# Attention rows scaled on VectorE and turned by a transposing transfer into the mixer's input, instead of by unit-matrix products on TensorE

## The chip, the cores and the metric

The kernel runs on 8 cores of one Trainium2 chip, in two dies of four. Every core executes the same program on its own data: one sample sequence of 1024 tokens and two prompt sequences of 256 tokens, 1536 tokens in all. The cores exchange nothing. The metric is the device time of the slowest core, in microseconds.

## The reference

One layer: modulated RMS norm, input projection, four Fourier heads and six heads of differential attention, output projection with a gated residual, then a convolutional gated feed-forward part. The change sits between the attention output and the output projection:

```python
s = einsum('bhqcd,bhkcd->bhcqk', q, k) * scale      # c = 0, 1: two score maps
p = softmax(s); a = p[:, :, 0] - lam * p[:, :, 1]
o = einsum('bhqk,bhkd->bhqd', a, v)                 # 128 channels per head
o = rmsnorm(o, subg) * (1.0 - lam_init)             # subg: one factor per channel
mix = concatenate([fourier_mix(xf), o], -1) @ w_out
x = x + gate1 * mix
```

A query row of o is divided by its own root mean square, and each of its 128 channels is multiplied with subg * (1 - lam_init).

## The kernel before

**Tiling.** Attention works on 18 groups of 512 query rows: six sample heads with their first 512 rows (query offset 0) alternate with six prompt heads (groups 0 to 11), then come the six sample heads with the other 512 rows (groups 12 to 17). A sample group meets 12 key tiles of 128, a prompt group 2; together 156 units. TensorE's program runs in steps. In step t it multiplies keys with queries of unit t (L710 and L711, one product for each score map, into PSUM banks 0 to 3 in two pairs), ScalarE takes the exponential of both maps in one instruction (L1023, 1024 columns), and two steps later or more TensorE multiplies it with the values (L731, eight products of 129 columns, banks 4 to 6; column 129 gives the softmax sum). Steps without a value unit, and steps with two, occur where groups meet.

**Finishing a group.** VectorE copies banks 4 to 6 out (L1226 to L1230), inverts the sums, and combines the two maps into rows `w_r` (L1243, four instructions). GpSimd squares them (L1492), VectorE sums the squares (L1249), ScalarE makes the reciprocal root (L992, L994), and VectorE in `scaled` forms `tsc` (L1257) and multiplies the rows with it into the bf16 tile `on_r` (L1259). Rows are queries there, but the output projection contracts over channels, so `transposes` (L688) multiplies each of four 128x128 pieces with the unit matrix `ident` into bank 7, and `to_mix` (L1264) evicts bank 7 into `mixT`, multiplying with the channel factor `sgs`, which lies on partitions there. Semaphores: `f_on` rows ready, `f_tr` products done, `f_ok` group in `mixT`.

**Bank 7** has other users: 16 quarters of the modulation products (L661), the output projection of the prompt block, eight columns of eight products, each cut into three parts for three steps (`out_proj`, L671), and a sum of squares (L680). `bank7_free` makes each user wait for the eviction of the one before it in `b7_users`. All of them are placed into steps by arithmetic ahead of the program: `tr_step` (11 or more steps after a group ends), `op_parts`, `ss_parts`. VectorE's work is sorted by `fin_order`, a list of keys made of these steps; it is an order only, VectorE runs through it as fast as its waits allow. The normalisation of the prompt block (`norm2_chunk`, L1295 and L1298, eight chunks "h2") is in it too.

**After attention** TensorE runs the output projection of sample block 0 (`out_proj_unit(1, m)`, L778, eight columns m; its inputs are the groups up to 10) with the products of group 17 after column 5, then of block 1, which waits until all 18 groups are in `mixT`. Behind these come three early feed-forward slices of the prompt block, and the feed-forward part from 435 us on. GpSimd issues weight loads; it waits for `f_ok` of all groups before the loads of slices 3 to 8. SP issues the transfers without a conversion: constants at the start, the stores of new keys and values, the output at the end. Between the last key store (199.9 us) and the first output store (655.8 us) SP issues nothing.

## Time and profile before

| | |
|---|---|
| median of 3 runs | 766.84 us (766.23 to 767.02) |
| the profiled execution, its own time | 768.1 us |
| its span, slowest core (core 2) | 767.1 us |
| shortest span (core 3) | 761.2 us |
| TensorE busy | 692.0 us, 90% |
| VectorE, ScalarE, GpSimd busy | 380.6, 356.6, 135.3 us |
| attention | about 199 to 386 us |
| feed-forward | from 435 us |

A busy figure counts the time in which an engine executes; matmuls overlap, so a busy TensorE is not one at its peak. Idle time of an engine matters only where somebody waits for it. "Granted clock" is the share of TensorE's full speed that the chip allowed.

### The profile page before, as it was taken

The page shows a single profiled execution, that of the slowest core. Times are in us where ns is not written, and L with a number is a line of the kernel's source. Part 1 is how long each engine was busy: PE and PEld are TensorE (multiplying, and loading weights), DVE is VectorE, ACT ScalarE, POOL GpSimd, SP SyncE. Part 2 cuts the span into 40 slices and gives each one's busy share as a digit, 9 for nine tenths or more (in the row PEclk, how much of TensorE's full clock was granted, in tenths as well). Part 3 has the DMA queues.
Part 4 walks back from the last instruction along what each step waited for, and adds up shares of the span by engine and source line. Part 5 has one row for each costly group of instructions (what it writes and reads, how often), then busy time and mean ns, then how long its engine had stood idle before and what let it go on. Part 6 is the DMA issues. An engine that isn't in the chain of part 4 may idle for free.

```text
span 767.1 us, 13221 instructions; the slowest of 8 cores (761.2 to 767.1 us)
## 1 busy us (share of the span) xinstructions
PE 692.0 (90%) x4522; PEld 344.1 (45%) x4522; DVE 380.6 (50%) x676; ACT 356.6 (46%) x466; POOL 135.3 (18%) x184
## 2 busy tenths in 40 slices
PE   1439789999898998999799999999999999999998
PEld 0114344454466665555444444444444444444443
DVE  0342635565467767444676755555555555211111
ACT  2327645455798899888724533333333323000000
POOL 6001625355322213010013001110011000000000
PEclk9999999999999999999989999999999999999999
DMA  8999812912396619500009903223333122311111
GB/s 232 160 202 212 173 42 57 205 47 107 65 159 101 110 26 185 120 3 1 1 1 162 155 0 56 45 40 55 55 56 56 29 47 38 79 66 58 52 61 55
DMA packets 29600, 64.64 MB, mean 84 GB/s; under 512 B 5344, under 2 KB 12896, under 8 KB 28384
## 3 DMA queue, kind: packets, MB, share of 16 engines
q0 software_dynamic: 20640, 50.34, 36.5%
q1 hardware_dynamic: 8896, 13.46, 5.1%
q8 instruction: 39, 0.64, 0.4%
q14 instruction: 25, 0.20, 0.1%
HBM read 93.15 MB, written 9.44 MB: 134 GB/s over the span
## 4 chain that ended last, share of the span: by engine, by line
PE 73%; DVE 7%; ACT 6%; issue 5%; DMA 5%; POOL 1%; DVEq 0%; ACTq 0%; POOLq 0%
PE ps_all L867 15%; PE ps_all L818 14%; PE ps_all L829 14%; PE ps_all L515 8%; PE ps_all L731 7%; DMA arena<-w_ada 5%; PE ps_all L710 4%; ACT arena L1023 4%; PE ps_all L615 3%; PE ps_all L778 3%; PE ps_all L671 2%; DVE arena L1295 2%; PE ps_all L613 1%; DVE arena L1243 1%; PE ps_all L524 1%
## 5 line engine op out<-in xcount | busy, mean ns | idle before, releaser
L1023 ACT ACTIVATE arena<-ps_all 128x1024 bf16<-128x1024 f32 x156 | 151.3, 1025 | 18.9 <-PE ps_all L711 18.3
L867 PE MATMUL ps_all<-arena 128*128 128x512 bf16 x528 | 114.1, 379 | 0.0
L829 PE MATMUL ps_all<-arena 128*128 128x512 bf16 x504 | 112.4, 379 | 0.8 <-DVE arena L1366 0.8
L818 PE MATMUL ps_all<-arena 128*128 128x512 bf16 x504 | 112.4, 379 | 0.7 <-DVE arena L1308 0.7
L731 PE MATMUL ps_all<-arena 128*128 128x129 bf16 x1248 | 96.9, 223 | 2.2 <-ACT arena L1023 2.1
L731 PEld LDWEIGHTS ps_all<-arena 128*128 128x128 bf16 x1248 | 72.3, 99 | 34.2 <-issue 33.7
L515 PE MATMUL ps_all<-arena 128*128 128x512 bf16 x336 | 83.2, 394 | 4.0 <-DVE arena L1129 4.0
L867 PEld LDWEIGHTS ps_all<-arena 128*128 128x128 bf16 x528 | 51.6, 98 | 62.4 <-issue 0.3
L829 PEld LDWEIGHTS ps_all<-arena 128*128 128x128 bf16 x504 | 49.2, 98 | 60.5 <-issue 1.2
L818 PEld LDWEIGHTS ps_all<-arena 128*128 128x128 bf16 x504 | 49.2, 98 | 60.4 <-issue 1.2
L1076 ACT ACTIVATE arena<-arena 128x1536 f32<-128x1536 f32 (+1 forms) x22 | 31.3, 1424 | 84.4 <-DVE arena L1369 75.6
L710 PE MATMUL ps_all<-arena 64*128 64x512 bf16 (+1 forms) x168 | 60.1, 370 | 6.5 <-ACT arena L1023 5.4
L1380 DVE SCALAR_TENSOR_TENSOR arena<-ps_all,mods,arena 128x512 f32<-128x512 f32 x24 | 18.0, 751 | 93.6 <-PE ps_all L867 93.6
L711 PE MATMUL ps_all<-arena 64*128 64x512 bf16 (+1 forms) x168 | 60.6, 373 | 0.0
L1373 DVE TENSOR_TENSOR arena<-arena,ps_all 128x512 bf16<-128x512 f32 x63 | 39.6, 683 | 37.2 <-ACT arena L1076 37.2
L1362 DVE SCALAR_TENSOR_TENSOR arena<-ps_all,vec,arena 128x1023 f32<-128x1023 f32 x22 | 28.2, 1282 | 58.6 <-ACT arena L1073 55.9
L515 PEld LDWEIGHTS ps_all<-arena 128*128 128x128 bf16 x336 | 33.3, 101 | 45.1 <-issue 10.9
L1068 ACT ACTIVATE arena<-ps_all,vec 128x1024 f32<-128x1024 f32 x22 | 26.5, 1202 | 48.5 <-PE ps_all L818 48.5
L1165 DVE SCALAR_TENSOR_TENSOR arena<-ps_all,vec,arena 128x512 f32<-128x512 f32 (+1 forms) x36 | 26.9, 747 | 41.0 <-ACT arena L937 41.0
L1498 POOL DMA_DIRECT2D arena<-w_gate x19 | 10.4, 547 | 162.8 <-PE ps_all L829 153.4
L1492 POOL TENSOR_TENSOR arena<-arena 128x512 f32<-128x512 f32 x18 | 19.0, 1056 | 107.9 <-DVE arena L1243 107.9
L928 ACT ACTIVATE arena<-ps_all 128x512 bf16<-128x512 f32 x36 | 21.4, 596 | 35.7 <-PE ps_all L515 35.4
(156 smaller groups left out, 808.1 us busy)
## 6 DMA issues: line engine op xcount, KB each, us to landing
arena<-w_ada POOLq DMA_DIRECT2D x24, 512.0 KB, 7.6
arena<-xT POOLq DMA_DIRECT2D x3, 2048.0 KB, 10.6
yT<-arena SPq DMA_DIRECT2D x24, 256.0 KB, 2.0
arena<-w_gate POOLq DMA_DIRECT2D x22, 256.0 KB, 3.9
arena<-w_up POOLq DMA_DIRECT2D x22, 256.0 KB, 5.2
arena<-w_down POOLq DMA_DIRECT2D x8, 704.0 KB, 7.7
arena<-xT POOLq DMA_DIRECT2D x8, 512.0 KB, 35.6
arena<-w_in POOLq DMA_DIRECT2D x3, 1024.0 KB, 33.7
```

The source lines that it names most:

```text
L515: ins = h.matmul(bank(pj_banks[u % 4]), win_slots[g][:, k, mc * 128:(mc + 1) * 128], hT[:, k, b * 512:(b + 1) * 512], start=(k == 0), stop ...
L710: h.matmul(bank(pr[0], n, c0), kt[0:64, :], q[0:64, :], start=True, stop=True)
L711: ins = h.matmul(bank(pr[1], n, c0), kt[64:128, :], q[64:128, :], start=True, stop=True)
L731: ins = h.matmul(o_region(r), E[:, r // 4, qb * 128:(qb + 1) * 128], v_tile(g, ti, qb), start=first and r % 3 == 0, stop=last, skip_group_ ...
L818: ins = h.matmul(bank(ffn_bank(f, b)), wg(f)[:, k, :], hT[:, k, b * 512:(b + 1) * 512], start=(k == 0), stop=(k == 7))
L829: ins = h.matmul(bank(ffn_bank(f, 3 + b)), wu(f)[:, k, :], hT[:, k, b * 512:(b + 1) * 512], start=(k == 0), stop=(k == 7))
L867: ins = h.matmul(bank(down_bank(j)), wd[d_][:, f, :], uT[:, f, b * 512:(b + 1) * 512], start=(f == 0), stop=(f == NFC - 1))
L1023: h.activation(out=E.rearrange("p c n -> p (c n)"), in_=ps_all[:, pr[0] * 512: pr[0] * 512 + 1024], func=AF.Exp, scale=0.125).then_inc(e_o ...
L1076: h.activation(out=t1[:, 0:cols], in_=t1[:, 0:cols], func=AF.Silu).then_inc(si_ok, 1)
L1165: h.scalar_tensor_tensor(out=dst, in0=src_, scalar=gcol, in1=ln_r[v % 2], op0=ALU.mult, op1=ALU.mult).then_inc(qn_ok, 1)
L1362: h.scalar_tensor_tensor(out=t1[:, 1:1024], in0=gs[:, 0:1023], scalar=w0, in1=t1[:, 1:1024], op0=ALU.mult, op1=ALU.add).then_inc(cv_ok, 1)
L1373: h.tensor_tensor(out=uT[:, f, b * 512:(b + 1) * 512], in0=t1[:, b * 512:(b + 1) * 512], in1=bank(ffn_bank(f, 3 + b)), op=ALU.mult).then_i ...
```

## The change

The channel factor comes in as a row, spread over all partitions by one more transfer on SP's queue at the start (`sgr`, 128x128 float), and is multiplied with 1 - LAM_INIT once on VectorE. `scaled` becomes four instructions that multiply the rows with `tsc` and with `sgr` in one go. A transposing transfer on SP's queue, one for each group, turns `on_r` into `mixT`. The unit-matrix products, the evictions, the constant `ident` and the bank-7 uses of both are gone; `f_ok` becomes two semaphores, for even and odd groups, that the transfers raise by 16. VectorE waits for the transfer of group g-2 before it overwrites `on_r`.

```diff
+        sgr = sb("sgr", [128, 128])
-        LN_AFTER, TR_AFTER = 8, 11
+        LN_AFTER, MIX_AFTER = 8, 15
-        g, t = p_last + 1, tr_step[p_last] + 2
-        while g < NG - 1 or len(op_parts) < 9:
+        t = end_step[p_last] + MIX_AFTER
+        while len(op_parts) < 9:
...
+            def mixed_ready(g):
+                h.wait_ge(f_ok[0], 16 * (g // 2 + 1))
+                if g > 0:
+                    h.wait_ge(f_ok[1], 16 * ((g + 1) // 2))
...
-                    h.wait_ge(f_ok, p_last + 1)
+                    mixed_ready(p_last)
...
-            def transposes(g):
-                h.wait_ge(f_on, g + 1)
-                bank7_free(("tr", g))
-                for qb in range(4):
-                    ins = h.matmul(bank(7, 128, qb * 128), on_r[g % 2][:, qb, :], ident, start=True, stop=True)
-                ins.then_inc(f_tr, 1)
...
+            h.wait_ge(d_sg, 16)
+            h.tensor_scalar(out=sgr[:], in0=sgr[:], scalar1=1.0 - LAM_INIT, scalar2=None, op0=ALU.mult).then_inc(sg_ok, 1)
...
-                h.tensor_tensor(out=on_r[s_], in0=w_r[s_], in1=tsc[s_].unsqueeze(2).to_broadcast([128, 4, 128]), op=ALU.mult).then_inc(f_on, 1)
-            def to_mix(g):
-                kind, hh, q0 = groups[g]
-                h.wait_ge(f_tr, g + 1)
-                h.tensor_scalar(out=mixT[:, 2 + hh, q0:q0 + 512], in0=bank(7), scalar1=sgs, scalar2=None, op0=ALU.mult).then_inc(f_ok, 1)
+                if g >= 2:
+                    h.wait_ge(f_ok[s_], 16 * (g // 2))
+                for qb in range(4):
+                    h.scalar_tensor_tensor(out=on_r[s_][:, qb, :], in0=w_r[s_][:, qb, :], scalar=tsc[s_][:, qb:qb + 1], in1=sgr[:],
+                                           op0=ALU.mult, op1=ALU.mult).then_inc(f_on, 1)
...
+            def transpose_rows(g):
+                kind, hh, q0 = groups[g]
+                h.wait_ge(f_on, 4 * g + 4)
+                if g >= 2:
+                    h.wait_ge(f_ok[g % 2], 16 * (g // 2))
+                h.dma_start_transpose(out=mixT[:, 2 + hh, q0:q0 + 512].rearrange("p (a b) -> p a b", a=4),
+                                      in_=on_r[g % 2].rearrange("p a b -> p (a b)")).then_inc(f_ok[g % 2], 16)
```

In steps: the prompt block's output projection occupied steps 99 to 138 and its sum of squares 142 to 144; now 101 to 131 and 135 to 138.

TensorE at steps 99 to 101, before (L688 is the end of group 11's products, L671 the first part of the output projection in step 99):

```order
L688 MATMUL ps_all<-cbf,arena 128x128 x4
L710 MATMUL ps_all<-arena 128x512
L711 MATMUL ps_all<-arena 128x512
L731 MATMUL ps_all<-arena 128x129 x8
L710 MATMUL ps_all<-arena 128x512
L711 MATMUL ps_all<-arena 128x512
L671 MATMUL ps_all<-arena 128x512 x3
L710 MATMUL ps_all<-arena 128x512
L711 MATMUL ps_all<-arena 128x512
L731 MATMUL ps_all<-arena 128x129 x16
```

And of the change (L693 and L694 are the scores, L714 the values, L661 the output projection):

```order
L693 MATMUL ps_all<-arena 128x512
L694 MATMUL ps_all<-arena 128x512
L693 MATMUL ps_all<-arena 128x512
L694 MATMUL ps_all<-arena 128x512
L714 MATMUL ps_all<-arena 128x129 x16
L693 MATMUL ps_all<-arena 128x512
L694 MATMUL ps_all<-arena 128x512
L714 MATMUL ps_all<-arena 128x129 x8
L661 MATMUL ps_all<-arena 128x512 x3
```

The first part moved from step 99, where no value unit stands, to step 101, and group 11's products before it are gone.

TensorE at the end of attention, before (L688 here is group 16; L778 the output projection of block 0):

```order
L710 MATMUL ps_all<-arena 128x512
L711 MATMUL ps_all<-arena 128x512
L731 MATMUL ps_all<-arena 128x129 x24
L688 MATMUL ps_all<-cbf,arena 128x128 x4
L731 MATMUL ps_all<-arena 128x129 x8
L778 MATMUL ps_all<-arena 128x512 x24
```

And of the change (L759 is that output projection, L752 its sum of squares):

```order
L693 MATMUL ps_all<-arena 128x512
L694 MATMUL ps_all<-arena 128x512
L714 MATMUL ps_all<-arena 128x129 x32
L759 MATMUL ps_all<-arena 128x512 x24
L752 MATMUL ps_all<-arena,cbf 128x512
```

Nothing stands between the last value units any more.

VectorE at the same place, before (from group 16's sum of squares, L1249, to its `scaled`, L1259; L1295 and L1298 are one normalisation chunk):

```order
L1249 TENSOR_REDUCE arena<-arena 128x4
L1252 TENSOR_TENSOR arena<-arena 128x4
L1295 TENSOR_TENSOR arena<-arena 128x512
L1298 TENSOR_SCALAR arena<-arena,G,mods 128x512
L1295 TENSOR_TENSOR arena<-arena 128x512
L1298 TENSOR_SCALAR arena<-arena,G,mods 128x512
L1295 TENSOR_TENSOR arena<-arena 128x512
L1298 TENSOR_SCALAR arena<-arena,G,mods 128x512
L1257 TENSOR_TENSOR arena<-arena 128x4
L1259 TENSOR_TENSOR arena<-arena 128x512
```

And of the change (L1229 is that sum of squares, L1276 and L1279 the chunk, L1244 `scaled`, L1206 the first copy of group 17's eviction):

```order
L1229 TENSOR_REDUCE arena<-arena 128x4
L1232 TENSOR_TENSOR arena<-arena 128x4
L1276 TENSOR_TENSOR arena<-arena 128x512
L1279 TENSOR_SCALAR arena<-arena,G,mods 128x512
L1237 TENSOR_TENSOR arena<-arena 128x4
L1244 SCALAR_TENSOR_TENSOR arena<-arena,sgr 128x128 x4
L1206 COPY arena<-ps_all 128x387
```

Three chunks stood between the two, and two more and `to_mix` behind them ahead of the eviction of group 17; now one chunk stands between, and the eviction follows `scaled` directly. The others moved ahead of group 16's sum of squares.

## Rows read from the trace of the kernel before

**Rows 1.** Windows, attention: busy of each engine, PEclk, DMA share, GB/s
```profile
197.00:386.00 189.00, 169.32 (x1983) 105.27 (x1984) 113.24 (x301) 163.03 (x203) 33.47 (x44) 0.98 0.43 78
```

**Rows 2.** Waits, 197 to 385 us: total us, times, longest
```profile
ACT arena L1023 <- PE ps_all L711: 18.3, 39, 1.7
...
PE ps_all L710 <- ACT arena L1023: 5.4, 14, 1.0
...
PE ps_all L688 <- DVE arena L1259: 4.1, 2, 4.0
...
PE ps_all L671 <- DVE arena L1264: 1.2, 1, 1.2
...
PE ps_all L688 <- DVE mods L1269: 1.0, 2, 0.8
```

**Rows 3.** Timeline: start, us, what; successive scores, four exponentials
```profile
268.73 0.39 PE L710 MATMUL ps_all<-arena 64*128 64x512 bf16 x1
...
269.61 0.39 PE L710 MATMUL ps_all<-arena 64*128 64x512 bf16 x1
...
375.49 3.77 ACT L1023 ACTIVATE arena<-ps_all 128x1024 bf16<-128x1024 f32 x4
```

**Rows 4.** Chain of work, shares by line, 197 to 380 us
```profile
by line: PE ps_all L731 27.7%; PE ps_all L710 16.4%; ACT arena L1023 16.2%; issue 10.4%; PE ps_all L671 7.8%; DVE arena L1243 3.9%; PE ps_all L661 2.3%; DVE arena L1228 2.0%; DVE arena L1295 1.5%; PE ps_all L688 1.4%; DVE arena L1230 1.4%; 
```

**Rows 5.** Groups by line: xcount, busy us, mean ns, idle before
```profile
L1243 DVE SCALAR_TENSOR_TENSOR arena<-arena 128x128 f32<-128x128 f32 x72 | 22.3, 369 | 0.6
...
L1264 DVE TENSOR_SCALAR arena<-ps_all,lam_t 128x512 bf16<-128x512 f32 x18 | 13.5, 748 | 10.7 <-PE ps_all L688 10.6
...
L1259 DVE TENSOR_TENSOR arena<-arena 128x512 bf16<-128x512 f32 x18 | 12.5, 693 | 2.6 <-DVE arena L1257 0.9
...
L1295 DVE TENSOR_TENSOR arena<-arena 128x512 f32<-128x512 f32 x24 | 16.2, 686 | 6.4 <-ACT arena L988 6.0
```

**Rows 6.** Windows, TensorE alone, end of attention: busy, PEclk, DMA, GB/s
```profile
380.00:384.30 4.30, 0.35 (x8) 0.89 0.00 0
...
388.00:390.00 2.00, 2.00 (x6) 0.50 0.00 0
```

**Rows 7.** Chain of work, 384 to 395 us: start us, us, what
```profile
384.88 0.87 PE ps_all L731 x8
...
385.75 7.42 PE ps_all L778 x24
...
393.17 0.21 PE ps_all L771
...
393.38 1.73 PE ps_all L778 x8
```

**Rows 8.** Timeline, ScalarE and VectorE at the end of attention
```profile
379.66 1.02 ACT L1023 ACTIVATE arena<-ps_all 128x1024 bf16<-128x1024 f32 x1
...
387.12 0.55 DVE L1226 COPY arena<-ps_all 128x387 f32<-128x387 f32 x1
...
389.22 1.26 DVE L1243 SCALAR_TENSOR_TENSOR arena<-arena 128x128 f32<-128x128 f32 x4
```

**Rows 9.** Timeline, group 11's root and TensorE's step 101
```profile
305.14 0.21 ACT L994 ACTIVATE arena<-arena 128x4 f32<-128x4 f32 x1
...
312.14 0.81 PE L671 MATMUL ps_all<-arena 128*128 128x512 bf16 x3
```

**Rows 10.** Windows, TensorE alone, same place: busy, PEclk, DMA, GB/s
```profile
305.00:310.00 5.00, 4.25 (x44) 1.00 0.96 266
```

**Rows 11.** SP issues: median landing; store of 139.0 us; DMA then
```profile
nkT<-arena SPq DMA_DIRECT2D x6, 256.0 KB, 2.0
...
arena<-lamv SPq DMA_DIRECT2D x1, 128.0 KB, 21.4
...
DMA to landing us min/median/max: 8.5/8.5/8.5
...
139.00:142.00 3.00, 1.00 0.96 290
```

More of the change, by code:

```diff
@@ L39, in build_nc @@
     lamv = din("lamv", [1, 256])
+    sgv = din("sgv", [1, 128])
     w_ada = din("w_ada", [24, 128, 8, 256])
@@ L182, in build_nc @@
         neglam = lam_t[:, 5:6]
-        sgs = lam_t[:, 6:7]
-        d_vec, d_cbf, d_lamb = [sem("d_" + n) for n in ("vec", "cbf", "lamb")]
+        d_vec, d_cbf, d_lamb, d_sg = [sem("d_" + n) for n in ("vec", "cbf", "lamb", "sg")]
         d_x = [[sem("d_x%d_%d" % (i, q)) for q in range(4)] for i in range(3)]
@@ L224, in build_nc @@
         f_ss, f_vv, f_ln, f_rs, f_t = sem("f_ss"), sem("f_vv"), sem("f_ln"), sem("f_rs"), sem("f_t")
-        f_on, f_tr, f_ok = sem("f_on"), sem("f_tr"), sem("f_ok")
+        f_on, sg_ok = sem("f_on"), sem("sg_ok")
+        f_ok = [sem("f_ok%d" % i) for i in range(2)]
         op_mm, x1_ok, sq2_ok, ss2_mm = sem("op_mm"), sem("x1_ok"), sem("sq2_ok"), sem("ss2_mm")
@@ L335, in build_nc @@
         assert len(set(ada_step)) == 16
-        taken = list(ada_step)
-        tr_step = [0] * NG
-        for g in range(p_last + 1):
-            t = end_step[g] + TR_AFTER
-            while t in two_av or any(abs(t - u) < 2 for u in taken):
-                t += 1
-            tr_step[g] = t
-            taken.append(t)
         op_parts = []
-        g, t = p_last + 1, tr_step[p_last] + 2
-        while g < NG - 1 or len(op_parts) < 9:
+        t = end_step[p_last] + MIX_AFTER
+        while len(op_parts) < 9:
             if t in two_av:
                 t += 1
-            elif g < NG - 1 and t >= end_step[g] + TR_AFTER:
-                tr_step[g] = t
-                g, t = g + 1, t + 2
-            elif len(op_parts) < 9:
+            else:
                 parts = [u for u in range(t, t + 5) if u not in two_av][:3]
@@ L355, in build_nc @@
                 t = parts[2] + (4 if len(op_parts) == 8 else 2)
-            else:
-                t += 1
         op_parts, ss_parts = op_parts[:8], op_parts[8]
         b7_users = [u for t_, u in sorted(
-            [(ada_step[n], ("ada", n)) for n in range(16)] + [(tr_step[g], ("tr", g)) for g in range(NG - 1)]
+            [(ada_step[n], ("ada", n)) for n in range(16)]
             + [(op_parts[j][0], ("op", j)) for j in range(8)] + [(ss_parts[0], ("ss", 0))])]
-        tr_step[NG - 1] = -1
-        b7_users.append(("tr", NG - 1))
         b7_before = {b7_users[i]: b7_users[i - 1] for i in range(1, len(b7_users))}
@@ L372, in build_nc @@
                            + [(end_step[g] + LN_AFTER + 1.5, "on", g) for g in range(NG - 1)]
-                           + [(tr_step[g] + 0.5, "mix", g) for g in range(NG - 1)]
                            + [(ada_step[n] + 0.5, "ada", n) for n in range(16)]
@@ L782, in out_proj_unit @@
                     sumsq2(i, m - 2)
-            h.wait_ge(f_ok, q0_last + 1)
+            mixed_ready(q0_last)
             h.wait_ge(e_ok, NA)
@@ L1323, in dve_program @@
                     scaled(g)
-                elif what == "mix":
-                    to_mix(g)
                 elif what == "ada":
@@ L1340, in dve_program @@
                     scaled(NG - 1)
-                if m == 5:
-                    to_mix(NG - 1)
             for m in range(8):
@@ L1499, in load_gu @@
                 h.dma_start(out=wu_r[s_], in_=w_up[f]).then_inc(d_gu[s_], 16)
-            h.wait_ge(f_ok, NG)
+            h.wait_ge(f_ok[0], 16 * (NG // 2))
+            h.wait_ge(f_ok[1], 16 * (NG // 2))
             h.wait_ge(h2_d, 8)
@@ L1522, in sp_program @@
             h.dma_start(out=lamb, in_=lamv.partition_broadcast(128)).then_inc(d_lamb, 16)
+            h.dma_start(out=sgr[:], in_=sgv.partition_broadcast(128)).then_inc(d_sg, 16)
             h.wait_ge(ada_mm, 8)
@@ L1547, in sp_program @@
                 store_keys(hh)
+            def transpose_rows(g):
[5 more added lines that the diff above has]
+                                      in_=on_r[g % 2].rearrange("p a b -> p (a b)")).then_inc(f_ok[g % 2], 16)
+            for g in range(NG):
+                transpose_rows(g)
             for j in range(24):
@@ L1572, in _consts @@
     ones = np.full((128, 128), 1.0 / D, np.float32)
-    ident = np.eye(128, dtype=np.float32)
     p = np.arange(128)
@@ L1579, in _consts @@
     perm[partner, p] = 1.0
-    cbf = np.stack([blk, ones, ident, perm], 1).astype(bf)
+    cbf = np.stack([blk, ones, perm], 1).astype(bf)
     t = np.arange(1024)
```

18 lines of the change are left out of this document (7 added, 11 removed).

## The prediction

> **What bounds the kernel now.** I read the stage windows first. In attention, 189 us long, TensorE is busy for 169 us and ScalarE for 163 [rows 1]: neither alone is the bound. The waits show them taking turns: ScalarE's exponentials wait 39 times for scores, 18.3 us in all, TensorE's scores wait 14 times for exponentials, 5.4 us [rows 2]. The timeline says why: in a bare step TensorE needs 0.88 us (269.61 less 268.73), and ScalarE's exponentials follow each other at (3.77 - 1.02) / 3 = 0.92 us [rows 3, 8]. Whatever else TensorE has in a step, it pays for nearly in full. After attention come the output projection, a stretch of VectorE and ScalarE work, and a feed-forward part in which TensorE has no gaps worth the name; that part needs the same time wherever it begins, so a microsecond saved ahead of it is saved at the end.
>
> The largest single wait of TensorE in attention is the products of group 16, which wait 4.0 us for the rows of L1259, because VectorE still runs normalisation chunks [rows 2]. The cost goes on after it: the granted clock is 0.50 at 388 to 390 us [rows 6], the lower of its two levels (1.2 GHz), behind a stretch in which TensorE did 0.35 us of work in 4.3. Eight value products take 0.87 us there, and 24 of the projection 7.42, where eight later take 1.73, so that 24 should take 5.2 [rows 7].
>
> **The change part by part.**
>
> *Products in the loop.* Sixteen groups' products stand in it. The chain of work gives L688 1.4% of 183 us, 2.6 us [rows 4]. With them go waits of 1.2 us (the projection for an eviction), 1.0 and 0.1 us (the products for bank 7 and for rows) [rows 2]. That is 4.9 us at most. A step freed of its products needs 0.88 us on TensorE, but ScalarE's 0.92 then sets it, and some products stood where TensorE would have waited anyway; I take 4.0 saved, from 1.5 to 4.9. The output projection's 64 products and the eight of the sum of squares only move, in price nothing.
>
> *End of attention.* Nothing stands ahead of the last value unit now. It needs only the last exponential, which ends at 380.68 [rows 8]. With 0.1 us to start and half of 0.87 for its products at full clock it is done at 381.2, and 24 projection products at 5.2 end at 386.4, against 393.17 [rows 7]: 6.7 us saved. Could be 5 if VectorE is late with the first residual, which it must write after group 17's eviction: from about 381.5 that takes 390.48 - 387.12 = 3.4 us [rows 8], so the residual is done near 385.7, in time.
>
> *VectorE.* Per group it loses 748 + 693 ns (L1264, L1259) and gains four instructions like L1243, 1.26 us in a quiet stretch [rows 8] or 4 x 369 ns in the mean [rows 5]. No change; nothing is saved there.
>
> *Step 101.* This is the new wait. The first projection part needs group 11 in `mixT`. Its root is ready at 305.35 [rows 9]; with `tsc` and four products of rows its rows are ready near 307.0. TensorE's part in step 101 starts at 312.14 [rows 9]; without the 0.65 us of step 99's part and 0.2 of products it would be 311.3. So the transfer has 4.3 us, whatever was saved earlier, as both ends move together. Before, `to_mix` did this in well under that. The DMA engines are busy then, share 0.96 [rows 10], with the output weights, the reload of x and the early slices. No transposing transfer is in the trace. Its bounds: a key store of 256 KB on SP's queue lands in 2.0 us alone; the one issued beside loads (share 0.96) took 8.5; a 128 KB transfer beside the loads at the start took 21.4 [rows 11]. The transposing one carries 128 KB. I take 8.5, the row nearest in queue and load: TensorE waits 4.2 us. The wait is no shorter than the 4.0 us one above, so I charge that one's clock loss too: 7.42 - 5.2 and 0.87 - 0.44, 2.7 us. Together 6.9, from 0 (landing in 4.3 or less) to 17.1 + 2.7 = 19.8. Behind it in TensorE's queue are the scores of step 102; ScalarE runs dry, and no later step has the room to make it up.
>
> *Block 1 after attention* needs group 17. Its rows are scaled behind the fourth residual: the fourth column ends at 386.4 + 0.2 + 1.7 = 388.3, the residual 0.8 later, the rows near 390.8. Block 0 ends at 386.4 + 0.2 + 5 x 1.94 = 396.3 (a column with its sum of squares 1.73 + 0.21 [rows 7]). The slack is 5.5 us with the DMA engines idle (share 0.00 [rows 6]); at 2.0 us nothing is lost. With the long row, less the 6.5 that loads add, 14.9: up to 9.4 + 2.7 lost. GpSimd's weight loads hang on the same semaphores and start earlier than now; no cost.
>
> *Elsewhere.* VectorE waits for the transfer of group g-2 before it writes `on_r`; pairs are at least 12 steps apart, 11 us, so only a transfer over some 8 us could show there. The transfer of `sgr` follows the one of 21.4 us by one issue [rows 11], and VectorE needs ScalarE's answer before it reaches it: 0, at most some tenths. SP has no other work in attention.
>
> Sum: -4.0 - 6.7 + 6.9 = -3.8. The profiled execution took 768.1 us (span 767.1), 1.3 above the median of 766.84. 764.3 in its own terms is **763.0 us** in the median.
>
> The Trainium skill, page "Advanced Engine Details and Errata", section "X-Bar Transpose (TRN2)", says that a transposing transfer is as fast as a regular one; by that rule the key store's rows are the right ones, and the sum stays.
>
> **The rivals.**
>
> *The transfer lands in time.* It has half the bytes of the key store, so the 6.5 us that loads add may halve: 5.3 us, a wait of 1.0 and no clock loss. Between that and no wait: 756 to 757 us. For it: the bytes. Against: two such transfers (groups 10 and 11) follow each other within 3 us.
>
> *Transposing is slow, and the change loses.* One mechanism: writing turned rows takes the queue longer than copying. With 10 us alone and 16.5 beside loads, step 101 waits 12.2 + 2.7 and block 1 waits 4.5 + 2.7: 22.1 - 10.7 = +11.4, 778 us. It decides from about 5.7 us alone: step 101 then costs 5.7 + 6.5 - 4.3 + 2.7 = 10.6, all that the change saves; at 5 to 6 us alone the result is no change, for which I keep 0.06 of this rival's chance. For it: the 21.4 us row, which shows how far a small transfer can stretch. Against: that one was spread from a single row, at the busiest time. The Trainium skill, page "VectorE: DVE Perf Modes", section "The three transpose paths", gives 1309 ns for a 128x128 bf16 piece on the DMA path; for four of them that is, as an estimate from the page, 5.2 us alone and 11.7 beside the loads, and the sum would be -4.0 - 6.7 + 7.4 + 2.7 = -0.6, 766.2 us. No row here tests it.
>
> *The saving is lost to VectorE.* Chunks of normalisation (0.69 us for L1295 [rows 5], about 1.4 with its partner) now stand ahead of group 16's sum of squares, whose root stands ahead of the last exponential on ScalarE. From step 138, when they can begin, to step 146, when the group's sums are ready, there are some 9 us for four chunks and one `scaled`, 7.3 us. Is VectorE late by 1 to 3 us, the last exponential is too: 764 to 766, no change. This is also the way in which the change would not do what it says: the wait at the end would stay under another name.
>
> **How the numbers follow.** Forecast 0.35, in time 0.25, slow transposing 0.25, VectorE 0.15. A measurement of this kernel can tell 0.2%, 1.5 us. Faster than 765.3: all of the second, most of the first, a part of the last, 0.60. Slower than 768.4: most of the third, the slow ends of the first and the last, 0.26. Between: 0.14. The range from 755 to 778 takes in the fast end with 4.9 saved in the loop and the slow rival's own value.
>
> **What would show it.** Right, if TensorE's projection part of step 101 waits 3 to 5 us for the transfer and a window behind it shows 0.5 granted clock; if the gap at 380 us is gone, with the clock at 1.00; if block 1 begins without a wait; and if landing reads 2 to 4 us at the end and 7 to 10 in the middle. Wrong, if landing alone is above 5.7 us, if VectorE's instructions take more than 0.37 us each, or if the last exponential waits for group 16's root.

## The result and the profile after

The changed kernel takes 782.88 us in the median of 4 runs (781.74 to 784.24), the kernel before 766.93 us (766.23 to 768.42, 4 runs) on the same chip: 1.020 times as long, 95% interval 1.0187 to 1.0213. The profiled execution took 783.03 us. Forecast were 763.0 us and a range of 755 to 778. The change is slower, and the time lies outside the range.

All cores are slower, not one: the spans are 775.3 to 781.9 us. Core 7 is the slowest. The waits of TensorE on it, 215 to 425 us, total, times and longest, answer to [rows 2]:

```profile
PE ps_all L714 <- DVE arena L1206: 14.3, 3, 13.1
PE ps_all L693 <- ACT arena L1002: 6.3, 17, 0.8
PE ps_all L693 <- issue: 3.9, 4, 3.3
```

The first was not there before, and of the third there was 0.3 us in all on core 2 (L710). L1206 is the eviction of a group's sums (L1226 before), and L714 the value products that need the freed banks. The same view of VectorE says why the eviction was late:

```profile
DVE arena L1244 <- DMA arena<-arena: 16.5, 2, 12.1
```

L1244 is the scaling of the rows; it waits for the transfer of group g-2 before it overwrites `on_r`. The chain of work of core 7, 290 to 332 us (start, us, what), puts the pieces in a row:

```profile
293.71 1.15 DVE arena L1244 x4
...
295.01 29.03 DMA arena<-arena
...
325.27 0.48 DVE arena L1206
...
325.89 2.04 PE ps_all L714 x16
```

Group 9's rows are ready at 294.9, its transposing transfer lands at 324.0. Group 10's rows have waited 12.1 us for group 8's, group 11's cannot be written until 324.0 (same buffer as group 9), and behind them in VectorE's queue stands the eviction of group 12. TensorE stood from 312.8 to 325.9. When it starts again, 16 value products take 2.04 us, where they take 1.07 at the full clock. Two lines say what else moved data, windows of core 7 (PE, PEld, DVE, ACT, POOL busy; PEclk; DMA share; GB/s):

```profile
300.00:305.00 5.00, 4.86 (x58) 3.14 (x57) 4.59 (x11) 4.00 (x6) 4.17 (x7) 1.00 0.96 143
...
315.00:320.00 5.00, 0.00 (x0) 0.00 (x0) 1.21 (x5) 0.00 (x0) 0.00 (x0) 0.50 1.11 182
```

The DMA engines are full with what GpSimd issued between 290.6 and 301.7 us: the output weights, the reload of x block 0 and six early slices of feed-forward weights. The line of the transposing transfer itself (issue on SP in ns, first and last start; landing min, median, max):

```profile
L1533 SPq DMA_TRANSPOSE arena<-arena x18: 1174/1177/2254, 224.7 to 412.4; - x18
...
DMA to landing us min/median/max: 2.4/3.3/29.0
```

So a turn of 128 KB is not slow: 2.4 us alone, close to the 2.0 us of the key store [rows 11]. On this core it took 11.9 and 9.7 us beside the loads of modulation weights (groups 0 and 1), and 26 and 29 us beside the large loads (groups 8 and 9; 23 to 30 us over all eight cores).

The end of attention went as forecast, but for one wait. The chain there, against [rows 7]:

```profile
402.32 0.61 PE ps_all L714 x8
402.93 5.18 PE ps_all L759 x24
408.11 0.21 PE ps_all L752
```

The 24 projection products take 5.18 us where they took 7.42. The only wait before the last value unit's products is the one for the last exponential. The timeline, ScalarE and then TensorE (in brackets the idle time before and what ended it), shows what lies behind it:

```profile
400.62 0.30 ACT L971 ACTIVATE arena<-arena,epsc 128x4 f32<-128x4 f32 x1 [0.71 <-DVE arena L1232]
...
402.32 0.61 PE L714 MATMUL ps_all<-arena 128*128 128x129 bf16 x8 [1.32 <-ACT arena L1002]
```

L971 begins group 16's root, which stands ahead of the last exponential on ScalarE; it waits for VectorE's sums. This is one of the signs that the prediction named for being wrong. It costs TensorE 1.3 us on cores 1 and 7, and at most 0.5 on the others.

**A ledger.** To see all terms at once I took from the timelines, for each of the 8 cores, the start of exponentials 0, 96, 104, 148 and 155 (L1023 before, L1002 after), of the projection of block 0 and of the down projection. Us between these points, read to within 0.1, medians of 8 cores; the last two lines are the slowest core of each kernel:

| kernel | first exponential at | 0 to 96 | 96 to 104 | 104 to 148 | 148 to 155 | to block 0 | to down projection |
|---|---|---|---|---|---|---|---|
| before | 196.5 | 107.5 | 9.2 | 56.5 | 7.5 | 5.8 | 264.2 |
| after | 199.0 | 106.1 | 23.7 | 57.2 | 9.6 | 1.5 | 262.0 |
| before, core 2 | 198.8 | 107.5 | 9.4 | 56.5 | 7.5 | 5.7 | 264.5 |
| after, core 7 | 198.5 | 110.9 | 24.9 | 57.3 | 9.5 | 1.6 | 262.0 |

Core 7 less core 2: -0.3 + 3.4 + 15.5 + 0.8 + 2.0 - 4.1 - 2.5 = 14.8 us, which is the difference of the two spans, 781.9 - 767.1. Four things are to be explained: 15.5 us at exponentials 96 to 104, 3.4 us before, 2.8 us behind, and why the end is cheaper. Experiments are given with the same columns.

### The profile page after: what moved, and what is told of

It reads as the page before. It is cut to its first block, busy times and chain, and to the rows that moved or that the text cites. A ratio compares the mean times of both kernels' runs of the same rounds, so it can differ in the third digit from the quotient of the medians.

```text
span 781.9 us, 13141 instructions; the slowest of 8 cores (775.3 to 781.9 us)
## 1 busy us (share of the span) xinstructions
PE 690.6 (88%) x4450; PEld 341.8 (44%) x4450; DVE 376.9 (48%) x712; ACT 356.2 (46%) x466; POOL 135.3 (17%) x184
## 2 busy tenths in 40 slices
DMA packets 39536, 67.04 MB, mean 86 GB/s; under 512 B 15152, under 2 KB 22832, under 8 KB 38320
## 4 chain that ended last, share of the span: by engine, by line
PE 69%; DMA 9%; DVE 7%; ACT 6%; issue 6%; POOL 1%; DVEq 0%; ACTq 0%; POOLq 0%; SPq 0%
PE ps_all L846 15%; PE ps_all L797 13%; PE ps_all L808 13%; PE ps_all L501 8%; PE ps_all L714 6%; DMA arena<-w_ada 5%; ACT arena L1002 4%; DMA arena<-arena 4%; PE ps_all L693 3%; PE ps_all L601 3%; PE ps_all L759 2%; PE ps_all L661 2%; DVE arena L1276 1%; PE ps_all L599 1%; DVE arena L1223 1%
## 5 line engine op out<-in xcount | busy, mean ns | idle before, releaser
L1002 ACT ACTIVATE arena<-ps_all 128x1024 bf16<-128x1024 f32 x156 | 150.2, 1026 | 40.6 <-PE ps_all L694 40.2
L714 PE MATMUL ps_all<-arena 128*128 128x129 bf16 x1248 | 99.9, 226 | 18.1 <-DVE arena L1206 14.3
L714 PEld LDWEIGHTS ps_all<-arena 128*128 128x128 bf16 x1248 | 74.3, 100 | 51.8 <-issue 51.2
L693 PE MATMUL ps_all<-arena 64*128 64x512 bf16 (+1 forms) x168 | 61.2, 375 | 12.1 <-ACT arena L1002 7.6
L694 PE MATMUL ps_all<-arena 64*128 64x512 bf16 (+1 forms) x168 | 61.8, 380 | 0.0
```

The costliest lines, as they stand in the source:

```text
L693: h.matmul(bank(pr[0], n, c0), kt[0:64, :], q[0:64, :], start=True, stop=True)
L694: ins = h.matmul(bank(pr[1], n, c0), kt[64:128, :], q[64:128, :], start=True, stop=True)
L714: ins = h.matmul(o_region(r), E[:, r // 4, qb * 128:(qb + 1) * 128], v_tile(g, ti, qb), start=first and r % 3 == 0, stop=last, skip_group_ ...
L1002: h.activation(out=E.rearrange("p c n -> p (c n)"), in_=ps_all[:, pr[0] * 512: pr[0] * 512 + 1024], func=AF.Exp, scale=0.125).then_inc(e_o ...
```

## The experiments

My theory: the transfers of groups 8 and 9 are held up by the large loads, and two row buffers turn that into a stop. Rivals: the transposing form itself; the number of buffers alone; any other effect of the new order.

**1. A plain copy in its place.** Only the kind of transfer changes. The rows go in unturned, so this kernel leaves out the transposition:

```diff
-                h.dma_start_transpose(out=mixT[:, 2 + hh, q0:q0 + 512].rearrange("p (a b) -> p a b", a=4),
-                                      in_=on_r[g % 2].rearrange("p a b -> p (a b)")).then_inc(f_ok[g % 2], 16)
+                h.dma_start(out=mixT[:, 2 + hh, q0:q0 + 512], in_=on_r[g % 2].rearrange("p a b -> p (a b)")).then_inc(f_ok[g % 2], 16)
```

> The changed kernel with a plain copy (same 128 KB, same queue, same places) where the transposing transfer stood; the rows go into the mixer's input unturned, so the values are not the reference's, the work is. Theory A (the transposing form is what suffers: its many packets under 512 bytes stand in the queues of the DMA engines behind the loads): the copies issued beside the output weights land in about 8 to 10 us as the key store did, not in 29; VectorE's wait of 12.1 us ahead of group 10's rows goes, TensorE's 13.1 us with it, and the time is 763 to 768. Rival B (any transfer on SyncE's queue stands behind these loads): landing stays at 20 us or more for groups 8 and 9 and the time stays at 780 to 784. Rival C (the 13 us have nothing to do with the transfer): time as now, landing short.

Measured 776.75 us, 1.0134 times the kernel before (1.0112 to 1.0156). From exponential 96 to 104 it takes 19.8 us in the median, against 23.7 with the transposing form and 9.2 before. The line of the copy, and TensorE's waits on core 6:

```profile
L1533 SPq DMA_DIRECT2D arena<-arena x18: 464/465/527, 226.9 to 406.3; - x18
...
DMA to landing us min/median/max: 1.9/3.1/20.4
```

```profile
PE ps_all L714 <- DVE arena L1206: 5.7, 3, 4.4
PE ps_all L661 <- DMA arena<-arena: 3.4, 1, 3.4
```

Theory A as written (8 to 10 us, 763 to 768) falls. Rival B holds in the main: a plain copy of 128 KB on SP's queue lands after 20.4 us there (group 9; 17 to 21 over the cores). Its time, 780 to 784, was missed too. About 10.6 of the 14.5 us between exponentials 96 and 104 belong to any such transfer in this place, some 4 to the transposing form, which brings 15152 packets under 512 bytes to the whole program where the copy brings 5648 (the page's DMA lines). The second wait is the one I had forecast at step 101, and here it has about the size I gave it. In all this kernel is 6.1 us faster than the changed one. The 2 us beyond those 4 lie ahead of exponential 96: the slowest core takes 106.0 us there for 110.9, as no core of this run shows the long wait of experiment 10, but starts 2.3 us later.

**2. Four row buffers.**

```diff
...
+        on_r += [dftp[:, i, :].rearrange("p (a b) -> p a b", a=4) for i in range(2)]
...
-                if g >= 2:
-                    h.wait_ge(f_ok[s_], 16 * (g // 2))
...
+                if g >= 4:
+                    h.wait_ge(f_ok[g % 4], 16 * (g // 4))
...
```

`f_ok` becomes four semaphores with it, and `mixed_ready` waits for all four.

> Four buffers for the rows in place of two (the two new ones lie in the constants of the Fourier stage, no longer read), nothing else. VectorE then waits for the transfer of group g-4, not g-2. Theory A (slow landing beside the loads; the buffers only decide who meets it first): VectorE's 12.1 us and TensorE's 13.1 us behind it go, but groups 8 and 9 still land at about 324, and 10 and 11 behind them at 325 or later, where the projection part of step 101 wants group 11 near 316: TensorE waits 8 to 12 us there, and the time is 775 to 782. Rival (two buffers are the whole trouble): no wait in step 101 over 2 us, the time 763 to 767.

779.76 us, 1.0172 times (1.0145 to 1.0199), inside theory A's range. TensorE, core 1, timeline (line numbers are one higher here, L662 is the projection part of step 101):

```profile
311.29 0.63 PE L715 MATMUL ps_all<-arena 128*128 128x129 bf16 x8
323.26 1.44 PE L662 MATMUL ps_all<-arena 128*128 128x512 bf16 x3 [11.35 <-DMA arena<-dftp]
```

The wait has moved from VectorE's queue to step 101 and kept most of its size (8.9 to 12.1 us on the eight cores). More buffers help little (3 us) while the landing is late; they mostly choose who meets it. They also have a price: from exponential 104 to 148 this kernel takes 58.5 us in the median core for 57.2, and experiment 12, the other with four buffers, 58.6. The loss stands where TensorE begins the projection columns, each of which now waits for four semaphores. That these waits are the reason is not shown.

**3. The loads that can wait, later.** The reload of x block 0 and the six slices are issued behind group 11's transfer, the output weights stay:

```diff
-                            + [(ada_step[15] + 2 + f, "gux", f) for f in range(NX)])
+                            + [(end_step[p_last] + 11 + f, "gux", f) for f in range(NX)])
...
                     h.dma_start(out=wout, in_=w_out).then_inc(d_wout, 16)
-                    reload_x(0)
                 elif what == "gux":
+                    if n == 0:
+                        h.wait_ge(f_ok[0], 16 * 6)
+                        h.wait_ge(f_ok[1], 16 * 6)
+                        reload_x(0)
```

> The changed kernel with the reload of x block 0 and the six early slices of the feed-forward weights held back on GpSimd until group 11's transfer has landed; the output weights stay where they are. Theory A: the engines are only full while the output weights come, from 291 to about 309, so groups 8 and 9 land near 305 to 310 (12 to 18 us instead of 26 to 29); VectorE's wait at group 10 (due about 308) is 0 to 2 us; groups 10 and 11 land in 2 to 5 us; the time is 764 to 768. Rival (the output weights alone do it): groups 8 and 9 take 20 us or more and the time is 775 or more.

766.70 us (10 runs), 1.0004 times the kernel before (0.9992 to 1.0016). Sixteen us are back by moving loads alone. From exponential 96 to 104 it takes 9.3 to 9.6 us (9.2 in the median before), and groups 8 and 9 land in 10 to 16 us beside the output weights alone. The transfer's line and the same windows as above, core 7:

```profile
DMA to landing us min/median/max: 2.4/3.6/14.2
```

```profile
300.00:305.00 5.00, 4.29 (x50) 2.70 (x48) 4.50 (x14) 4.01 (x5) 2.07 (x2) 1.00 1.01 196
...
315.00:320.00 5.00, 5.00 (x50) 2.67 (x48) 1.16 (x4) 3.54 (x4) 4.16 (x7) 1.00 0.66 216
```

**4. The output weights later too**, behind group 9's transfer (the same kind of edit for `wout`).

> As the one before, and the output weights held back too, until group 9's transfer has landed (about 298). Theory A: groups 8 and 9 land in 2.4 to 4 us; the output weights come from 298 to 316; groups 10 and 11, issued at 308 and 311, land beside them, at the latest when they are done, 316 to 318, against step 101 at about 316: TensorE waits 0 to 3 us there. The time is 763 to 769. Rival (the delay is not the loads): nothing changes, 780 to 784.

767.70 us, 1.0011 times (0.9993 to 1.0028). Groups 8 and 9 are quick (2.4 to 5.1 us); the projection part of step 101 now waits for group 11, which meets the output weights, on five cores (0.3 to 3.0 us). It gives nothing over the third. Cause and size of the 15.5 us are settled.

What is left is that the kernel with late loads ties, where the forecast without a wait at step 101 was 756 to 757. Its columns: 199.0; 106.1; 9.3; 57.1; 9.9; 1.6; 262.0. The median core does gain: 762.3 us over its runs, against 763.5 before. The slowest core, which sets the time, does not (765.5 against 765.6). The next runs take that apart.

**5. The factor row's load, later.**

```diff
-            h.dma_start(out=sgr[:], in_=sgv.partition_broadcast(128)).then_inc(d_sg, 16)
...
             h.dma_start(out=dftp, in_=c_dftp).then_inc(d_dftp, 16)
+            h.dma_start(out=sgr[:], in_=sgv.partition_broadcast(128)).then_inc(d_sg, 16)
```

> The kernel with the late loads (reload of x and early slices behind group 11's transfer), and the load of the channel factor's row moved on SyncE from the start to behind the Fourier constants; its scaling on VectorE stands ahead of group 0's rows. In the traces the first exponential comes at 193.3 to 198.8 us on the cores of the kernel before (median 196.5) and at 197.6 to 200.6 (median 199) in the four kernels with the early load. Theory A (the 128 small rows beside the first loads delay the start): the median goes back to 196 to 197 and the time falls by 1.5 to 2.5 us against the late-loads kernel, to 764 to 765. Rival B (the start only varies by chance, or the smaller constant table does it): the median stays at 198 to 199.5 and the time at 766 to 767.

The row's scaling on VectorE moves with it, to group 0's rows. 767.41 us, 0.9999 times (0.9987 to 1.0012). The first exponential comes at 196.4 to 200.6 us, median 197.8: between the two theories, and the latest core is as late as ever. The start differs by core, by 1.0 to 5.7 us within a kernel. In the changed kernel and in each of its eleven variants the latest core starts at 199.5 to 200.8, in the kernel before and in experiment 7 at 198.8. That the row's load does this is not shown.

**6. The normalisation chunks later**, where they stood before.

```diff
-                           + [(ss_parts[2] + 3.5 + 1.5 * k, "h2", k) for k in range(8)])
+                           + [(ss_parts[2] + 9.5 + 1.5 * k, "h2", k) for k in range(8)])
```

> The kernel with the late loads, and the eight normalisation chunks of VectorE keyed six steps later, where they stood in the kernel before (147.5 to 158 in place of 141.5 to 152), nothing else. Theory A (chunks now stand ahead of group 16's eviction; TensorE waits 0.65 us for it behind a wait of 0.52 for ScalarE, and the granted clock falls, 16 value products taking 2.04 us in place of 1.07): the wait and the fall go, exponentials 148 to 152 take 4.1 us as before, not 6.7, and the time falls 1.5 to 3 us to 764 to 765. Rival B (the chunks are then late at the end and hold up the first residuals of block 0): what is saved is lost behind the last exponential, time 766 to 768.

771.22 us, 1.0044 times (1.0027 to 1.0061), above the ranges of both theories. The stretch 148 to 155 falls from 9.9 to 7.8 us as theory A says, but the one to the down projection grows from 262.0 to 270.4, more than rival B expected. VectorE's chunks are not hidden at the end of attention; they are only paid for in another place.

**7. The kernel before, with group 16's products in the tail.** No transposing transfer; TensorE's order alone:

```diff
-        tr_step[NG - 1] = -1
+        tr_step[NG - 2] = tr_step[NG - 1] = -1
...
             for m in range(8):
                 out_proj_unit(1, m)
+                if m == 2:
+                    transposes(NG - 2)
...
```

> The kernel before, with one thing changed: group 16's unit-matrix products stand behind the third projection column of block 0, as group 17's stand behind the sixth, and not ahead of the last value products. No transposing transfer. Theory A (the 6.7 us at the end of attention hang on that one place in TensorE's order and not on the transfers): TensorE's wait of 4.0 us and the clock's fall go, and the time is 6 to 7 us under that of the kernel before, 760 to 761. Rival B (VectorE's chunks then hold up the eviction of group 17 or the first residuals, or bank 7 is late): half of it or less, 763 to 767. It is also a second look at when attention starts without the channel factor's row.

768.67 us, 1.0019 times (1.0009 to 1.003): no gain, a small loss, above the ranges of both theories. The wait of 4.0 us goes (to block 0: 1.6 us for 5.8), and 5.8 us come behind it (270.0 for 264.2). TensorE, core 6:

```profile
380.71 5.34 PE L779 MATMUL ps_all<-arena 128*128 128x512 bf16 x24
390.87 0.58 PE L772 MATMUL ps_all<-arena,cbf 128*128 128x512 bf16 x1 [4.82 <-ACT arena L1018]
...
391.68 3.62 PE L779 MATMUL ps_all<-arena 128*128 128x512 bf16 x8
```

VectorE, same core, is why (L1298 is a chunk, L1229 the eviction of group 17, L1283 the residual for which ScalarE's square and then TensorE wait):

```profile
384.85 0.69 DVE L1298 TENSOR_TENSOR arena<-arena 128x512 f32<-128x512 f32 x1
...
386.11 0.55 DVE L1229 COPY arena<-ps_all 128x387 f32<-128x387 f32 x1
...
389.26 1.41 DVE L1283 SCALAR_TENSOR_TENSOR arena<-ps_all,mods,arena 128x512 f32<-128x512 f32 x2
```

The wait of [rows 2] had covered VectorE's chunks. Without it a wait of 4.8 us takes its place, with the slow clock behind it (eight products in 3.62 us for 1.73). So the missing products alone give the end nothing. In the changed kernel its gain needs the chunks to have been done earlier as well, as experiment 6 shows from the other side. What earlier chunks would give with the products in place was not run.

**8. The projection at its old steps**, in the late-loads kernel: columns 3 to 7, the sum of squares and with them the chunks stand where they stood before, columns 0 to 2 stay.

```diff
+        op_parts = [[101, 102, 103], [105, 106, 107], [109, 110, 111], [115, 116, 117],
+                    [119, 120, 121], [125, 126, 127], [129, 130, 131], [135, 137, 138]]
+        ss_parts, t = [142, 143, 144], 148
```

> The kernel with the late loads, and the output projection's parts of columns 3 to 7 and the sum of squares at the steps that they had in the kernel before (115 to 138 and 142 to 144, in place of 113 to 131 and 135 to 138), the chunks with them. Theory A (the loop lost by the closer projection parts and the bare steps behind them, 3.5 us from step 96 on): the loop from exponential 100 to the last takes 69 us as before instead of 73, time 763 to 764. Rival B (only the chunks' place matters): as in the experiment with the later chunks, 764 to 765 and no lower. Rival C: neither matters, 766 to 767.

771.02 us, 1.0041 times (1.0023 to 1.0058): slower than all three theories gave. The loop from exponential 104 to 155 does fall, from 67.0 to 62.6 us (medians; 64.0 before), and the stretch to the down projection rises from 262.0 to 269.5. The loop's price and the end's gain are two sides of one choice, when VectorE can have the chunks.

**9 and 11. Mending the last steps.** In the late-loads kernel the eviction of group 16 was late behind the fourth chunk, TensorE (core 2) waited 0.65 us and the granted clock fell to 0.50:

```profile
371.15 0.39 PE L694 MATMUL ps_all<-arena 64*128 64x512 bf16 x1
372.19 2.04 PE L714 MATMUL ps_all<-arena 128*128 128x129 bf16 x16 [0.65 <-DVE arena L1206]
```

```diff
-                           + [(ss_parts[2] + 3.5 + 1.5 * k, "h2", k) for k in range(8)])
+                           + [(ss_parts[2] + 3.5 + 1.5 * k + (0.7 if k >= 3 else 0), "h2", k) for k in range(8)])
```

> The kernel with the late loads, and VectorE's normalisation chunks from the fourth on keyed 0.7 of a step later (146.7 in place of 146.0 and so on), so that the fourth stands behind group 16's eviction and not ahead of it. Theory A (this one chunk makes the eviction late, TensorE waits 0.65 us behind a wait of 0.5, and the granted clock falls for four steps): exponentials 148 to the last take 7.5 to 8 us as in the kernel before, not 9.5 to 9.9, the stretch behind attention stays at 262 us to the down projection, and the time falls by 1.5 to 2 us, to 765. Rival B (the clock falls for the waits on ScalarE in the bare steps, eviction or not): 9.5 us stay.

767.47 us, 1.0002 times (0.9992 to 1.0012). The wait is gone, 16 value products take 1.08 us, and yet 9.6 us remain from 148 to 155, for a reason that neither theory had. Core 2, ScalarE and then TensorE:

```profile
380.02 0.30 ACT L971 ACTIVATE arena<-arena,epsc 128x4 f32<-128x4 f32 x1 [1.95 <-DVE arena L1232]
```

```profile
381.71 0.80 PE L714 MATMUL ps_all<-arena 128*128 128x129 bf16 x8 [2.56 <-ACT arena L1002]
```

Group 16's root, which stands ahead of the last exponential, waits for VectorE's sums behind the chunks. This is the path that my rival on VectorE described, and that the changed kernel itself shows on two cores. The next run puts those sums ahead:

```diff
-                           + [(end_step[g] + 5.7, "ss", g) for g in range(NG - 1)]
+                           + [(end_step[g] + (3.6 if g == NG - 2 else 5.7), "ss", g) for g in range(NG - 1)]
```

> The kernel with the late loads and the fourth chunk behind group 16's eviction, and now also group 16's sum of squares on VectorE ahead of the sixth chunk and not behind the seventh (key 149.6 in place of 151.7). Theory A (VectorE's queue is the bound in the last steps; in the run with the fourth chunk moved, ScalarE stood 1.95 us without the sums that group 16's root needs, TensorE 2.56 us ahead of the last value products, and the clock fell behind them): both waits go, exponentials 148 to the last take 7.5 to 8 us, the stretch behind attention 262 us, and the time falls by 1.5 to 2 us against the late-loads kernel, to 764.5 to 765.5. Rival B (GpSimd's squares of group 16 are not ready so early and hold up the chunks): 9 us or more stay.

766.55 us, 0.9986 times (0.9971 to 1.0001), where theory A gave 764.5 to 765.5. From exponential 148 to 155 it now takes 7.5 us on every core, as in the kernel before. The stretch to the down projection takes 264.1 us for 262.0, so nearly all of the gain is lost again. TensorE's sum of squares waits there (core 4):

```profile
391.62 0.38 PE L752 MATMUL ps_all<-arena,cbf 128*128 128x512 bf16 x1 [1.89 <-ACT arena L994]
```

In experiments 6, 7, 8, 9 and 11 each order of VectorE's queue that removed a wait around the end of attention brought another behind it; none of the orders tried gained at both.

**10. TensorE's wait for nothing the profile shows.** On core 7 of the changed kernel:

```profile
229.29 0.55 PE L651 MATMUL ps_all<-sT,arena 128*128 128x2 bf16 x16
233.11 0.58 PE L693 MATMUL ps_all<-arena 64*128 64x512 bf16 x1 [3.26 <-issue]
233.11 0.60 PE L694 MATMUL ps_all<-arena 64*128 64x512 bf16 x1
233.65 1.92 PE L714 MATMUL ps_all<-arena 128*128 128x129 bf16 x16
```

With the slow clock behind it this costs 4.8 us of the first 96 exponentials (106.1 without, 110.9 here), on core 1 3.6. Where such a wait stands, it is between 227 and 242 us, and on some cores only.

The late-loads kernel with plain copies for the first eight groups, whose rows go in unturned:

```diff
+                if g < 8:
+                    h.dma_start(out=mixT[:, 2 + hh, q0:q0 + 512],
+                                in_=on_r[g % 2].rearrange("p a b -> p (a b)")).then_inc(f_ok[g % 2], 16)
+                    return
```

> The kernel with the late loads, with a plain copy in place of the transposing transfer for groups 0 to 7, those that run beside the loads of the modulation weights (their rows go into the mixer's input unturned, so these values are not the reference's); groups 8 to 17 as in the changed kernel. Theory A (TensorE's waits for nothing that the profile shows, 2.4 to 3.5 us at 230 to 242 us on 1 to 3 of 8 cores, come with transposing transfers beside those loads): no core shows one over 2 us, and the first 96 exponentials take 106.0 to 106.5 us on all eight; the time, which the slowest core sets, falls by 2 to 4 us, to 763 to 764. Rival B (these waits would come whatever kind of transfer runs): one to three cores still show them, time 766 to 767.

764.61 us, 0.9978 times (0.9967 to 0.9989), 2.1 us under the late-loads kernel, which ran on another chip (medians 766.70 and 764.61; against the kernel before, each on its own chip, 1.0004 and 0.9978). No core shows such a wait over 2 us; three wait 1.3 to 1.6 us for ScalarE at 231 us instead and take 107.7 to 108.1, the other five 106.0.

**12. The same idea with all groups turned:** the run with the sums ahead, four buffers, and the transfers of groups 0 and 1 held back:

```diff
...
-                h.wait_ge(f_on, 4 * g + 4)
+                h.wait_ge(f_on, 4 * g + 4 if g > 1 else 12)
...
```

> The kernel of the run with the sum of squares ahead, with four row buffers (two in the Fourier constants), and with the transposing transfers of groups 0 and 1 held back on SyncE until group 2's rows are written (about 243 us in place of 225). Theory A (TensorE's unexplained waits of 2.4 to 3.5 us at 230 to 242 us on some cores come with these two transfers): they go, the slowest core loses none, and the time is 761.5 to 763.5, under the kernel before by 0.4 to 0.7%. Rival B (the waits come with whatever transposing transfer runs beside the loads, and move with them to 245 to 255 us): time 764.5 to 766.

765.64 us, 0.9985 times (0.9975 to 0.9995). It is the fastest kernel here that leaves nothing out, 0.15% under the kernel before; theory A's range was missed, by 2 us at its near end. Rival B's range holds the time, but not for rival B's reason: no wait stands at 245 to 255 us. The price of four buffers, 1.5 us (experiment 2), is most of what was missed. One core of eight still shows the wait, shorter (core 2):

```profile
231.44 0.58 PE L694 MATMUL ps_all<-arena 64*128 64x512 bf16 x1 [2.17 <-issue]
```

At that moment no transposing transfer is in flight; the first is issued at 242.66. Counted over all profiles of this case: with transposing transfers beside the modulation loads, a wait of this kind over 2 us on 17 of 72 cores (nine kernels), up to 3.5 us; without, on 1 of 40 (the kernel before, experiments 1, 7, 10 and 12), up to 2.2. The waits are more frequent and longer with the transfers, which are not their only cause.

The traces show one thing more about these waits. Every page counts packets that bring instructions; that of the changed kernel says:

```profile
q8 instruction: 39, 0.64, 0.3%
```

These are 39 packets of 16 KB, and from one to the next TensorE executes some 113 products on average. Their times are in the traces. All 17 long waits stand ahead of one of two products in TensorE's order, the 1167th (14 of them) or the 1281st (3; some cores' records lack 14 products, which is allowed for here), and in these three the packet begins inside the wait. Ahead of the 1167th product (or the one in its place in the kernel before), on 64 of the 112 cores the last packet had begun 53 or more products earlier, and none of them waits. On the other 48 it had begun at most 37 products earlier, and 45 of them wait, 0.2 to 3.5 us, in the kernel before too; the three waits of experiment 10 are among them. On no core does this product start less than 2.3 us after the packet. So the waits go with a late packet of instructions. Why it is late on some cores is open, and so is why up to 6.0 us pass from a late packet to the product with transposing transfers beside the loads, but at most 3.3 without. No run moved the packets, so that they are the cause is not shown.

## Why the prediction was wrong

*Step that failed first: "pairs are at least 12 steps apart, 11 us, so only a transfer over some 8 us could show there".* The sentence is right, but the wait was charged at nothing, although the paragraph on step 101 took 8.5 us for the same transfer and had 21.4 as its bound. I used the long landing for one waiter (step 101) and not for the other (VectorE's double buffer), which comes first. Measured: 29.0 us of landing, 12.1 us of VectorE, 13.1 us of TensorE behind the eviction that I did not name as queued there. In experiments 1 and 2 the wait at step 101 shows as forecast in kind; in the changed kernel it is covered.

*The size of the landing.* I took the key store's row, 8.5 us, as "the row nearest in queue and load", and the bound of 21.4 from the start of the program. A plain copy in this very place takes 20.4. The row of 21.4 was the nearer one. What decides here is the amount of load queued beside the transfer: groups 8 and 9 land in 2.4 to 5.1 us without a large load (experiment 4), in 10 to 16 beside 2 MB (experiment 3) and in 23 to 30 in the changed kernel, where 2 MB of output weights, 2 MB of x and 1.5 MB of slices come within 11 us of issue. The bound of 19.8 us lost in the sum was stated (-10.7 + 19.8 = +9.1, some 776 us in the median) and nearly reached the result, but the forecast and most of its chance stayed with the short one.

*Alone, the transfer is quick.* 2.4 us: the rival "transposing is slow" is wrong in its mechanism, although its time, 778, is the nearest of the four. A part of it is right beside the loads, where the transposing form takes 29.0 us and the copy 20.4. The Trainium skill, page "Advanced Engine Details and Errata", section "X-Bar Transpose (TRN2)", says that a transposing transfer is as fast as a regular one. Alone that comes near, with 2.4 us against 1.9 for a plain copy of the same bytes (experiment 1); beside the loads it does not hold, by the two numbers above. The Trainium skill, page "VectorE: DVE Perf Modes", section "The three transpose paths", gives 1309 ns for one piece, from which I had estimated 5.2 us alone for four pieces. The trace shows 2.4.

*Products in the loop, -4.0.* Over the first 96 exponentials 1.4 us (107.5 to 106.1 in the median core) and, with the projection at its old steps (experiment 8), 1.4 more (64.0 to 62.6). Together 2.8, inside the bounds of 1.5 to 4.9, and 1.2 short of the value taken.

*"The output projection's 64 products and the eight of the sum of squares only move, in price nothing": wrong.* Closer parts and earlier chunks cost 4.4 us in the loop (62.6 to 67.0): 2.0 to 2.4 of it in the last seven exponentials by VectorE's queue (experiments 6, 9, 11). In the rest TensorE's sum of squares waits 1.0 to 1.3 us for ScalarE's last square, against 0.5 to 0.7 in experiment 8; what makes up the remainder is open. The part in the last seven exponentials was the rival with 0.15.

*End of attention, -6.7.* Measured 4.2 + 2.2 = 6.4 us, and the clock at 1.00: the number holds, but the reason given for it is not enough. Experiment 7 removes the same wait and gains nothing; experiments 6 and 8 lose the gain while the products are gone. So the closeness of the number is in part luck. I had checked that VectorE was "in time" for the first residual, for the new order of its queue, and not asked what paid for that order.

*Block 1, VectorE's four instructions, the factor row, the start.* Block 1 starts without a wait (transfer 3.0 us). Four instructions take 1.14 us (L1244), no more than L1259 and L1264 together. The later start, 2.5 us in the median core and 0.7 to 2.0 in the latest, was forecast as 0; its cause is open. The waits of experiment 10 stood in no term; in the changed kernel the slowest core has one.

## What to carry to other kernels

Where a transfer takes over what an engine did, take its landing time beside the heaviest load that can be in flight then, and use that number for everyone who waits, the overwriting of its source included; and read what stands behind that waiter in its queue. Loads that nobody needs soon belong behind a transfer that somebody needs now: moving the reload and the early slices gave back 16 us here, more buffers 3. A wait on one engine can be the cover of work on another, so removing it is worth only what the second engine has to spare.

## What the hardware showed unexpectedly

A transfer of 128 KB within the core, on another queue than large loads and issued among them, lands nearly when they are done: 2.4 us alone, 26 and 29 us beside 5.5 MB of loads, 20.4 as a plain copy. On core 7 the last of these loads landed at 324.3 us and group 9's transfer, issued at 295.0 ahead of the six slices, at 324.0. A transposing one costs SP 1.17 us to issue, the copy 0.46. The granted clock fell to 0.50, the lower level (1.2 GHz), behind waits of TensorE of 13.1 and 3.3 us, and on core 2 of the late-loads kernel behind two of 0.52 and 0.65 us with two products between them. On cores 4 and 7 of that kernel the same two waits left it at 1.00.
